# Attention with a lag of two groups, and the last MoE experts run in pairs of jobs with two weight slots

## What was changed

In the attention stage the transposes of a group come two steps behind its logits and the product three, which gives 12 steps in place of 11 and three buffers (`LP`) for the weights in place of two. The fillers are handed out anew; `hid` (the first matmuls of the compressed keys) becomes one, and `wP01`, `wP10` and `wP11` get banks 2, 3 and 0 in place of bank 7. On ACT and DVE some pieces of the stage ahead of it change places (one `convolved` each of ACT, the copies of `params` and `T0c1`).

In the MoE expert 30 leaves the ring and becomes a job beside expert 31. Jobs run in pairs, each of the two with a slot and signals of its own, and their steps are interleaved. The table of jobs has 10 entries, those that are empty point at padding, and the loop runs over pairs. The counts of the loop are read ahead of the ring's last part. Weights of the next layer's first projection chunk (`w_in`) wait for the end of the jobs, which they did not before.

```diff
-NEX = NE - 1
-NJOB = 8
+NEX = NE - 2
+NPAIR = 5
+NJOB = 2 * NPAIR
...
-JOB_SLOT = (E0 + N_RING) % NSLOTS
-JOB = NEX % 3
+JOB_SLOTS = [(E0 + N_RING + u) % NSLOTS for u in range(2)]
+JOBS = [(NEX + u) % 3 for u in range(2)]
...
-FILLERS = [[["qA"], [], []],
-           [["qB"], ["kB"], []],
-           [["comp"], [], []],
-           [["kcT"], ["clog"], []],
-           [["yB"], [], ["cPT"]],
+LAG = 2
+FILLERS = [[["hid"], ["qA"], []],
+           [["qB"], [], []],
+           [["kB"], ["comp"], []],
+           [[], [], ["yB"]],
+           [["kcT"], [], ["clog"]],
+           [[], [], ["cPT"]],
            [["cO0"], ["cO1"], []],
            [["yC0"], ["yC1"], []],
            [["wP00"], [], []],
            [["wP01"], [], []],
            [["wP10"], [], []],
            [[], [], ["wP11"]]]
-assert len(FILLERS) == N_GROUPS_ATT + 2
+N_STEPS = N_GROUPS_ATT + LAG + 1
+FILLER_BANK = {"hid": 6, "wP01": 2, "wP10": 3, "wP11": 0}
+assert len(FILLERS) == N_STEPS
...
-        uses += [(f, 7) for f in FILLERS[s][0]]
-        if 1 <= s <= N_GROUPS_ATT:
-            uses += [(f"PA{s - 1}", 4), (f"PB{s - 1}", 5)]
-        uses += [(f, 7) for f in FILLERS[s][1]]
-        if s >= 2:
-            uses += [(f"O{s - 2}", 6)]
-        uses += [(f, 7) for f in FILLERS[s][2]]
+        uses += [(f, FILLER_BANK.get(f, 7)) for f in FILLERS[s][0]]
+        if 0 <= s - LAG < N_GROUPS_ATT:
+            uses += [(f"PA{s - LAG}", 4), (f"PB{s - LAG}", 5)]
+        uses += [(f, FILLER_BANK.get(f, 7)) for f in FILLERS[s][1]]
+        if s > LAG:
+            uses += [(f"O{s - LAG - 1}", 6)]
+        uses += [(f, FILLER_BANK.get(f, 7)) for f in FILLERS[s][2]]
...
-BANK_USES += [("yA0", 0), ("yA1", 1)] + [("wo00", 4), ("wo01", 5), ("wo10", 6), ("wo11", 7)]
+BANK_USES += [("yA0", 1), ("yA1", 4), ("wo00", 5), ("wo01", 6), ("wo10", 7), ("wo11", 2)]
...
-        LP = [carve(768, start=xT_at), carve(768, start=xT_at + 768)]
+        LP = [carve(768, start=xT_at), carve(768, start=xT_at + 768), carve(768, start=ARENA)]
...
-                used = [(y_full.sem, y_full.at(lay, 0)), (slot_left.sem, slot_left.at(lay, 0)),
-                        (y_full.sem, y_full.at(lay, -1)),
+                used = [(slot_left.sem, slot_left.at(lay, 0)), (slot_left.sem, slot_left.at(lay, 0)),
+                        (y_full.sem, y_full.at(lay, 0)),
...
+                for e in (4, 5, 6, 7, 8):
+                    load_expert(lay, e, (E0 + e - 1) % NSLOTS, e - 4 if e < 7 else e - 3)
+                sp.wait_ge(jobs_made.sem, jobs_made.at(lay, 1))
+                settle(sp)
+                n_pairs, before = job_counts(sp)
+                with sp.Fori(0, (NEX - 9) // 3) as it:
                     for u in range(3):
-                        e = it * 3 + (7 + u)
-                        load_expert(lay, e, (E0 + 6 + u) % NSLOTS, e - 3)
-
-                sp.wait_ge(jobs_made.sem, jobs_made.at(lay, 1))
+                        e = it * 3 + (9 + u)
+                        load_expert(lay, e, (E0 + 8 + u) % NSLOTS, e - 3)
+
+                sp.wait_ge(gu_done.sem, gu_done.at(lay, NEX - 1))
                 settle(sp)
                 sp.wait_ge(y_full.sem, y_full.at(lay, NEX - 2))
                 settle(sp)
-                n_jobs, before = job_counts(sp)
-                with sp.Fori(0, n_jobs) as it:
-                    q = lay * NE + job_entry(sp, 1, it, NE - 1)
-                    wait_job(sp, "gu_done", before + it)
-                    load_gate_up(q, w_gu(JOB_SLOT), job["gu_landed"].sem)
-                    wait_job(sp, "y_full", before + it)
-                    load_down(q, w_dn(JOB_SLOT), job["dn_landed"].sem)
+                with sp.Fori(0, n_pairs) as it:
+                    for u in range(2):
+                        q = lay * NE + job_entry(sp, 1, it, u, NE - 1)
+                        wait_job(sp, u, "gu_done", before + it)
+                        load_gate_up(q, w_gu(JOB_SLOTS[u]), job[u]["gu_landed"].sem)
+                        if u == 1:
+                            wait_job(sp, 0, "gu_done", before + it + 1)
+                            settle(sp)
+                        wait_job(sp, u, "y_full", before + it)
+                        load_down(q, w_dn(JOB_SLOTS[u]), job[u]["dn_landed"].sem)
...
-                for s in range(N_GROUPS_ATT + 2):
+                for s in range(N_STEPS):
                     if s < N_GROUPS_ATT:
                         logits(s)
                     for use in FILLERS[s][0]:
                         filler(use)
-                    if 1 <= s <= N_GROUPS_ATT:
-                        turn_weights(s - 1)
+                    if 0 <= s - LAG < N_GROUPS_ATT:
+                        turn_weights(s - LAG)
                     for use in FILLERS[s][1]:
                         filler(use)
-                    if s >= 2:
-                        weighted(s - 2)
+                    if s > LAG:
+                        weighted(s - LAG - 1)
...
-                pe.wait_ge(y_copied.sem, y_copied.at(lay, NEX))
-                pe.wait_ge(y_stored.sem, y_stored.at(lay, NEX))
-                pe.wait_ge(hT_ready.sem, hT_ready.at(lay, NEX))
                 settle(pe)
-                n_jobs, before = job_counts(pe)
-                with pe.Fori(0, n_jobs) as it:
+                with pe.Fori(0, n_pairs) as it:
                     g = before + it
-                    wait_job(pe, "xw_ready", g + 1)
-                    wait_job(pe, "gu_landed", g + 1, 32)
-                    gate_up(JOB, w_gu(JOB_SLOT), range(KM)).then_inc(job["gu_done"].sem, 1)
-                    wait_job(pe, "h_ready", g + 1)
-                    turn_h().then_inc(job["hT_full"].sem, 1)
-                    wait_job(pe, "hT_ready", g + 1)
-                    wait_job(pe, "dn_landed", g + 1, 16)
-                    down(JOB, w_dn(JOB_SLOT)).then_inc(job["y_full"].sem, 1)
-                    wait_job(pe, "y_copied", g + 1)
-                    wait_job(pe, "y_stored", g)
-                    turn_result(JOB).then_inc(job["yT_full"].sem, 1)
-
-
-                pe.wait_ge(y_stored.sem, y_stored.at(lay, NEX))
-                wait_job(pe, "y_stored", before + n_jobs)
+                    for u in range(2):
+                        wait_job(pe, u, "xw_ready", g + 1)
+                        wait_job(pe, u, "gu_landed", g + 1, 32)
+                        gate_up(JOBS[u], w_gu(JOB_SLOTS[u]), range(KM)).then_inc(job[u]["gu_done"].sem, 1)
+                    for u in range(2):
+                        wait_job(pe, u, "h_ready", g + 1)
+                        turn_h().then_inc(job[u]["hT_full"].sem, 1)
+                        wait_job(pe, u, "hT_ready", g + 1)
+                        wait_job(pe, u, "dn_landed", g + 1, 16)
+                        down(JOBS[u], w_dn(JOB_SLOTS[u])).then_inc(job[u]["y_full"].sem, 1)
+                    for u in range(2):
+                        wait_job(pe, u, "y_copied", g + 1)
+                        wait_job(pe, 1 - u, "y_stored", g + u)
+                        turn_result(JOBS[u]).then_inc(job[u]["yT_full"].sem, 1)
+
+
+                wait_job(pe, 1, "y_stored", before + n_pairs)
...
-                    if g >= 1:
-                        full(f"PA{g - 1}")
-                        evac(PT[(g - 1) % 2][:, 0:4, :], bank(f"PA{g - 1}").rearrange("p (i n) -> p i n", i=4),
-                             f"PA{g - 1}")
+                    if g >= LAG:
+                        full(f"PA{g - LAG}")
+                        evac(PT[(g - LAG) % 2][:, 0:4, :], bank(f"PA{g - LAG}").rearrange("p (i n) -> p i n", i=4),
+                             f"PA{g - LAG}")
...
+                act.wait_ge(yT_full.sem, yT_full.at(lay, NEX - 1))
                 settle(act)
-                n_jobs, before = job_counts(act)
-                with act.Fori(0, n_jobs) as it:
+                with act.Fori(0, n_pairs) as it:
                     g = before + it
-                    o = job_entry(act, 0, it, NSLOT)
-                    wait_job(act, "gu_done", g)
-                    act.activation(xw[JOB], xs[:, :, bass.ds(o, WIN)], ACT.Copy).then_inc(job["xw_ready"].sem, 1)
-                    wait_job(act, "gu_done", g + 1)
-                    wait_job(act, "h_ready", g)
-                    silu(JOB).then_inc(job["sg_ready"].sem, 1)
-                    wait_job(act, "hT_full", g + 1)
-                    wait_job(act, "y_full", g)
-                    copy_hT().then_inc(job["hT_ready"].sem, 1)
-                    wait_job(act, "y_full", g + 1)
-                    wait_job(act, "yT_full", g)
-                    copy_y(JOB).then_inc(job["y_copied"].sem, 1)
+                    for u in range(2):
+                        o = job_entry(act, 0, it, u, NSLOT)
+                        wait_job(act, u, "gu_done", g)
+                        act.activation(xw[JOBS[u]], xs[:, :, bass.ds(o, WIN)], ACT.Copy).then_inc(job[u]["xw_ready"].sem, 1)
+                    for u in range(2):
+                        wait_job(act, u, "gu_done", g + 1)
```

(115 more changed lines are left out.)

79 lines of the change are left out of this document (33 added, 46 removed), and 2 rows, old and new, of the table BANK_USES.

## The computation

```python
for l in range(DEPTH):
    # norm, then one input projection (D_IN = 2554 columns) split over the groups
    # A: 6 heads, three branches: compressed keys, selected keys, window
    # B: 4 mLSTM heads;  C: 6 heads of latent attention
    # the three outputs are normalised, joined and projected by w_out, then added to x
    # norm, then hier_moe, then added to x
def hier_moe(...):
    e_top, e_idx = lax.top_k(jax.nn.softmax(el_sel, axis=-1), TOP_K_INNER)   # TOP_K_INNER = 2
    h = jax.nn.silu(jnp.einsum('nd,edf->nef', xt, w_gate)) * jnp.einsum('nd,edf->nef', xt, w_up)
    y = jnp.einsum('nef,ne,efd->nd', h, combine, w_down)
```

## Where the time went without the edit

| what | before |
|---|---|
| time, median of 3 runs | 1066.34 us (1060.44 to 1067.08) |
| the profiled execution's own time | 1061.44 us |
| its span in the trace | 1059.6 us |
| mean granted clock of PE | 0.932 |
| PE busy | 903.5 us (85%) |
| DVE / ACT busy | 295.4 us (28%) / 264.7 us (25%) |
| moved by DMA | 247.48 MB, mean 234 GB/s |
| chain that ended last | PE 54%, DMA 23%, DVE 9%, ACT 4% |

### One profiled run, no edit

The page is one execution under the profiler, slowest core; times in us unless marked ns, Lnnn a source line. Parts: engine busy times, 40 slices in busy tenths (PEclk is TensorE's granted clock), DMA queues, the critical chain, the costliest instruction groups (busy, mean ns, idle before and its releaser), DMA issues.

```text
span 1059.6 us, 15077 instructions
## 1 busy us (share of the span) xinstructions
PE 903.5 (85%) x4958; PEld 521.0 (49%) x4958; DVE 295.4 (28%) x835; ACT 264.7 (25%) x700; POOL 75.2 (7%) x80
## 2 busy tenths in 40 slices
PE   4979897898998888887697988788989988888767
PEld 3644774464554444444373567545645444444323
DVE  2136654244111111112203475423431111111102
ACT  2132353121232222222202224412122222222111
POOL 0170000004000000000007100000400000000000
PEclk9989867899999999998898988789999999999899
DMA  8952200071999999997328103003469999999550
GB/s 248 350 131 80 108 14 1 0 287 71 357 367 422 422 421 422 423 379 247 120 80 228 58 23 120 1 1 148 170 262 362 422 423 422 421 422 422 212 238 40
DMA packets 64453, 247.48 MB, mean 234 GB/s; under 512 B 22537, under 2 KB 24809, under 8 KB 39060
## 3 DMA queue, kind: packets, MB, share of 16 engines
q1 hardware_dynamic: 63132, 242.45, 58.5%
q0 software_dynamic: 704, 2.77, 0.9%
q10 hardware_dynamic: 568, 1.65, 0.4%
HBM read 245.79 MB, written 2.63 MB: 234 GB/s over the span
## 4 chain that ended last, share of the span: by engine, by line
PE 54%; DMA 23%; DVE 9%; ACT 4%; issue 4%; POOL 2%; SPq 1%; ACTq 1%; DVEq 0%; POOLq 0%
DMA ring<-in_moe_w_up 23%; PE PS L1089 13%; PE PS L723 6%; PE PS L1099 5%; PE PS L959 5%; PE PS L736 3%; PE PS L1221 3%; PE PS L1079 3%; PE PS L1015 2%; PE PS L1044 2%; PE PS L989 1%; POOL arena L655 1%; PE PS L1105 1%; DVE arena L1881 1%; ACT arena L1241 1%
## 5 line engine op out<-in xcount | busy, mean ns | idle before, releaser
L1089 PE MATMUL PS<-ring,arena 128*64 128x256 f32 x2048 | 267.9, 405 | 60.6 <-DMA ring<-in_moe_w_up 49.9
L1089 PEld LDWEIGHTS PS<-ring,arena 128*64 128x64 f32 x2048 | 141.6, 139 | 187.9 <-issue 65.0
L2083 DVE COPY arena<-PS 128x512 f32 x66 | 45.7, 692 | 299.9 <-PE PS L1105 299.9
L1099 PE MATMUL PS<-ring,arena 128*64 128x512 f32 x512 | 120.7, 593 | 1.8 <-ACT arena L1462 1.8
L723 PE MATMUL PS<-ring,arena 128*128 128x512 f32 (+2 forms) x320 | 120.6, 536 | 0.0
L723 PEld LDWEIGHTS PS<-ring,arena 128*128 128x128 f32 x320 | 59.0, 199 | 55.7 <-issue 48.1
L1459 ACT ACTIVATE arena<-PS 128x128 f32<-128x128 f32 x66 | 18.3, 277 | 170.3 <-PE PS L1089 170.3
L1099 PEld LDWEIGHTS PS<-ring,arena 128*64 128x64 f32 x512 | 35.0, 135 | 50.6 <-issue 39.9
L959 PE MATMUL PS<-ring,arena 128*128 128x512 f32 x80 | 49.0, 774 | 8.8 <-DVE x L1859 8.8
L1462 ACT ACTIVATE arena<-PS 128x128 f32<-128x128 f32 x66 | 18.3, 277 | 143.2 <-PE PS L1094 143.2
L1241 ACT ACTIVATE arena<-PS 128x512 f32<-128x512 f32 (+7 forms) x60 | 30.5, 523 | 90.8 <-PE PS L998 38.3
(11 more groups left out here) (314 smaller groups left out, 908.2 us busy)
## 6 DMA issues: line engine op xcount, KB each, us to landing
ring<-in_moe_w_gate SPq DMA_DIRECT2D x64, 1024.0 KB, 12.4
ring<-in_moe_w_up SPq DMA_DIRECT2D x64, 1024.0 KB, 14.5
ring<-in_moe_w_down SPq DMA_DIRECT2D x64, 1024.0 KB, 10.8
ring<-in_w_in SPq DMA_DIRECT2D x6, 2048.0 KB, 10.8
ring<-in_w_out SPq DMA_DIRECT2D x4, 2048.0 KB, 8.4
ring<-in_w_in SPq DMA_DIRECT2D x2, 2632.0 KB, 10.5
ring<-in_w_in SPq DMA_DIRECT2D x2, 1440.0 KB, 11.7
ring<-in_nsa_cmp_w SPq DMA_DIRECT2D x4, 512.0 KB, 13.0
```

The costliest lines, as they stand in the source:

```text
L1089: ins = pe.matmul(PS[k * WIN:(k + 1) * WIN, u % 3, 0:FE], xw[u % 3][:, m, :], w[:, :, m, k:FE:2], start=(m == 0), stop=(m == KM - 1))
L1099: ins = pe.matmul(PS[k * WIN:(k + 1) * WIN, 4 + u % 3, :], hT[:, f, :], w[:, f, k * 512:(k + 1) * 512], start=(f == 0), stop=(f == 1))
L2083: return dve.tensor_copy(ysT[:, :, bass.ds(o, WIN)].rearrange("p (k j) n -> p k j n", k=2), PS[:, 7, :].rearrange("p (j k n) -> p k j n", ...
```

## A guess before measuring

The prediction took the attention stage and the end of the experts as bounds: 16 us from attention, 10 and 3 us from the experts, 29 us in sum, less 4 us, giving 1041 us, between 1028 and 1057 us with 8 chances in 10.

## Timing with the edit

Faster: a run takes 4.8% less time than it did.

| what | before | after |
|---|---|---|
| time, median of 4 runs | 1063.39 us | 1011.77 us (1006.75 to 1016.41) |
| ratio | | 0.9518, 95% interval 0.9447 to 0.9588 |
| span of the profiled execution | 1059.6 us | 1012.3 us |
| mean granted clock of PE | 0.932 | 0.95 |
| PE busy | 903.5 us | 883.2 us (87%) |

A forecast was written before the change was run, and what follows sets the result against it.

The forecast's parts named there:

- Two stretches bound the kernel where the change acts: The forecast counted gains only in the attention stage, 16 us for both layers, and at the end of the experts.
- Attention, 16 us forecast: Attention stage of both layers: longer lag and own banks for `wP` gain 8 us a layer, 16 us for both.
- The two terms of the sum: Attention, per layer: 4 us of PE's idle time removed and 5 us given back by the clock on three `wP`.
- The end of the experts, 13 us forecast: End of the experts: jobs in pairs and expert 30 as a job gain 10 us in layer 1, 3 in layer 0.
- The later load of `w_in` hides under the end of the layer: Between layers: loading the next layer's first projection weights later was given no cost in the sum.
- The 4 us taken off: Deducted from the summed gain of 29 us, since a shorter wait often only uncovers the next one.

## Looking back

### Why the prediction was wrong

The forecast was 1041 us (1028 to 1057), 25 us faster; measured were 1011.8 us, 51.6 us faster. By kernels that have only a part of the change, the reordering of ScalarE's and VectorE's work ahead of the attention brought 30.3 us (forecast: nothing), the attention's part 23.8 us (forecast: 16 us), and the MoE part nothing that can be measured, 3.6 us slower by the medians (forecast: 13 us). Step by step:

- **"Two stretches bound the kernel where the change acts": this step failed.** It counted the attention and the end of the experts, and gave nothing to the stage ahead of them, where the change only swaps pieces on ScalarE and VectorE; it gave no reason for that. With that swap alone the old kernel took 1031.99 us, 30.3 us less. It is the main cause of the measured outcome. GpSimd's convolution of the mLSTM inputs is 25 us long. In the old kernel it started late (31.4 us after the first projection, behind a copy of its weights, `params`, that stood late in VectorE's program), and ScalarE and then VectorE stood for its result with work behind them that PE needed: ScalarE 13.9 us ahead of the copy of `T3c0`, so that PE idled 5.6 us. VectorE stood 4.6 us for the convolution and then 7.2 us for PE's product `T0c1`, both ahead of its next long chain, and PE idled 2.9 us ahead of `num`. Behind such waits PE ran in part at 1.2 GHz: the same sixteen matmul records took 9.54 us after the wait and 7.03 us without it. With matmuls whose results nobody reads put into the two waits PE's clock stayed at full speed, and about 7.4 us of the stage came back by it. In the trace of the kernel before, the windows of 53 to 132 us in layer 0 have a granted clock of 0.87 to 0.93; the forecast does not ask what PE waited for in them.
- **What carries those 30 us** is several edits in series. The weights' copy moved up alone gave 12.4 us. ScalarE's passes moved down alone gave 0.7 us, since VectorE then stood 12.1 us for the same convolution and PE waited 5.3 us at the next place. VectorE's use of the result moved down alone gave nothing. These two together gave 18.4 us. The rest of VectorE's half, with one PSUM copy (`T0c1`) handed to ScalarE, brought it to 23.6 us without ScalarE's passes moved, and to 30.3 us with them. How much of the step from 12.4 to 23.6 us is the copy's and how much is VectorE's later use of the result was not separated.
- **Attention, 16 us forecast: too low.** Between the kernel with the reordering alone (1031.99 us) and the one with the attention's part added (1008.21 us) lie 23.8 us. The two terms of the sum came as said: banks of their own for the partial output projections took away two waits of 4.4 us in sum in layer 0 (forecast: 4 us), and the four projections took 19.9 us in place of 24.2 us there (forecast: 5 us; each is five float32 matmuls, which the profile shows as ten records and the forecast calls ten matmuls). But PE lost more of its idle time than those two waits: it idled 8.7 us in place of 14.5 us in layer 0's attention and 10.8 us in place of 16.4 us in layer 1's. And the clock differed by layer, 0.75 in place of 0.78 in layer 0 and 0.84 in place of 0.80 in layer 1. So the stage took 81.6 and 75.7 us in place of 84.1 and 84.4 us, though 2.8 us of `hid` came into each. Layer 0's stage, with the same code, took 75.9 us at a granted clock of 0.84 in the profile of the kernel with the MoE part put back; why the clock came out lower in the one profile than in the other is open, and so is how much the longer lag and how much the banks brought.
- **The end of the experts, 13 us forecast: the sum left out a cost.** The pairs did what was expected of them: from expert 29's gate matmuls to the end it took 48.5 us in place of 57.5 us in layer 1 (forecast: 10 us less) and 27.4 us in place of 33.4 us in layer 0 (forecast: 3 us less). But with the whole MoE part put back the kernel took 1008.21 us, no slower than the 1011.77 us with it. The larger job table and the early reading of the loop's counts hold VectorE ahead of the first expert. PE waits 3.8 us there in place of 0.6 us with the MoE part put back, then runs slower for a moment, and expert 29 starts 211.0 and 210.1 us after the first gate matmul in place of 205.1 and 205.3 us. Between those two kernels the traces have 12.5 us gained at the two ends, 10.8 us lost ahead of them and 2.7 us lost at the start of layer 1, which leaves nothing. The Trainium skill advises in "GPSIMD Engine Reference", section "4.1 Engine selection", to keep elementwise work on VectorE and off GpSimd; for this table, whose ten steps of 0.5 us on VectorE hold the first expert, no run here shows another place to be better.
- **"The later load of `w_in` hides under the end of the layer": missed.** Layer 1's first projection came 32.5 us after the end of layer 0's jobs in place of 29.8 us; with the MoE part put back it was 29.8 us again. PE does not wait for the load itself. It waits for VectorE's normalisation, and VectorE idles 6.2 us ahead of it in place of 3.4 us, with nothing in the profile that it waits for. Both profiles show two transfers of the queue `instruction` (0.02 MB) in that gap. In the kernel before they are alone on the DMA engines; in the kernel after `w_in` moves beside them at a mean of 342 GB/s. That the load of instructions at the loop's turn gets slower beside `w_in` fits this and was not tested.
- The 4 us taken off "because a shorter wait often only uncovers the next one" name the right effect. It was at work in the projection stage, where one freed engine alone gave nothing.

### What to carry to other kernels

Where PE waits for a copy by ScalarE or VectorE, look in that engine's own timeline for what it stood for just before. If it is a slow result of a third engine, free every engine that has this result in the middle of its program; freeing one only moves the stand to the next. Ask also what lets the slow engine start: here the earlier place of two copies of 0.2 us each gave 12.4 us.

When a diff only changes the order of work on a helper engine, price it from the waits and the clock of that stage like any other part; and when a loop is set up by a table, add the time to make the table to the price of the loop.

### What the runs showed of the hardware

PE's time after a short wait was the surprise. 2.9 us of idling before `num` were followed by a slower stretch in each of the five kernels that had this wait in layer 1; the kernels without the wait did not have it. In the kernel before and then in the kernel after, two of the small matmuls there, from PE's timeline:

```profile
623.77 0.63 PE L837 MATMUL PS<-arena 128*128 128x65 f32 x2
```

```profile
592.37 0.39 PE L850 MATMUL PS<-arena 128*128 128x65 f32 x2
```

After waits of 1.6 and 1.7 us (the runs with the weights' copy moved up and ScalarE's passes in their old place) the sixteen records behind them took the full-speed 7.03 us, and after 5.6 us they took 9.54 us. Waits do not account for every fall of the clock: in the kernel before and in both of those runs the 32 records of a later projection took 15.70 us in place of 14.00 us, with no wait in PE's timeline since the sixteen records. In the kernel before and then in the kernel after:

```profile
594.79 15.70 PE L723 MATMUL PS<-ring,arena 128*128 128x512 f32 x32
```

```profile
568.79 14.00 PE L736 MATMUL PS<-ring,arena 128*128 128x512 f32 x32
```

What made PE slow there is open.

A float32 matmul of 128x256 shows as two records and takes 0.44 us at 2.4 GHz (24 of them in 10.53 us); counted as one record of half the length it misled the size of the added work by a factor of two.

GpSimd needs 0.99 us for a multiplication by a column on 128x256 elements (four in 3.98 us), where a VectorE TENSOR_SCALAR with constants on 128x256 takes 0.29 us in the same kernel, and 1.26 us for an addition on 128x512, for which VectorE takes 0.69 us.
